# Reordering the input stage of a fused retention and gating block, and moving its loads in larger pieces

**Profiler page.** How to read it: one execution, slowest core, us unless ns; L and a number is a source line. 1 busy time by engine, 2 the same in 40 slices (tenths; PEclk the granted TensorE clock), 3 DMA queues, 4 the chain that set the end, 5 groups by cost and what they waited for, 6 DMA issues and landing times.

```text
span 846.4 us, 14911 instructions; the slowest of 8 cores (839.9 to 846.4 us)
## 1 busy us (share of the span) xinstructions
PE 787.5 (93%) x4672; PEld 429.8 (51%) x4672; DVE 441.1 (52%) x747; ACT 413.1 (49%) x888; POOL 326.7 (39%) x409
## 2 busy tenths in 40 slices
PE   0387889999999999999999999999999999999997
PEld 0244455766667566655544545444444444444443
DVE  0326647787887787764424458882112211111576
ACT  2597447758766867786646562222111111111444
POOL 1205513771675267337622236662434232211000
PEclk9999999999999999999999999999999999999999
DMA  8997491115211522651126113001332322210485
GB/s 168 214 210 181 64 162 27 38 40 99 39 42 36 93 49 36 107 103 43 26 63 140 51 20 82 1 1 50 82 93 50 101 50 50 50 51 1 174 297 225
DMA packets 50220, 72.08 MB, mean 85 GB/s; under 512 B 36448, under 2 KB 36832, under 8 KB 48736
## 3 DMA queue, kind: packets, MB, share of 16 engines
q0 software_dynamic: 5904, 29.66, 20.2%
q1 hardware_dynamic: 44096, 41.21, 17.1%
q10 hardware_dynamic: 144, 0.26, 0.1%
HBM read 84.00 MB, written 8.39 MB: 109 GB/s over the span
## 4 chain that ended last, share of the span: by engine, by line
PE 84%; DMA 6%; ACT 4%; DVE 2%; issue 2%; POOL 1%; SPq 1%; ACTq 0%; DVEq 0%; POOLq 0%
PE ps L351 57%; PE ps L512 10%; PE ps L652 7%; PE ps L555 5%; DMA sb_wm<-wm 3%; DMA sb_xs<-x 2%; PE ps L617 2%; PE ps L572 1%; PE ps L759 1%; ACT sb_junk L809 1%; DVE sb_rtmp L1168 1%; POOL sb_q L1459 1%; DVE sb_rtmp L1167 0%; ACT sb_hxT L835 0%; ACT sb_hxT L820 0%
## 5 line engine op out<-in xcount | busy, mean ns | idle before, releaser
L351 PE MATMUL ps<-sb_hxT,sb_w4s 128*128 128x512 bf16 x512 | 115.7, 379 | 0.1
L1411 DVE TENSOR_TENSOR sb_sga<-ps,sb_sga 128x512 f32<-128x512 f32 x32 | 22.1, 692 | 174.9 <-ACT sb_sgb L1079 174.9
L1078 ACT ACTIVATE sb_sga<-ps 128x512 f32<-128x512 f32 x32 | 19.1, 597 | 178.2 <-PE ps L351 178.2
L1589 POOL TENSOR_TENSOR sb_mT<-sb_sga,sb_sgb 128x512 bf16<-128x512 f32 x32 | 40.4, 1263 | 155.0 <-DVE sb_sgb L1412 155.0
L512 PE MATMUL ps<-sb_hxT,sb_wh 128*128 128x512 bf16 x384 | 89.7, 379 | 0.0
L351 PEld LDWEIGHTS ps<-sb_hxT,sb_w4s 128*128 128x128 bf16 x512 | 50.0, 98 | 60.4 <-issue 0.2
L1473 POOL TENSOR_TENSOR sb_qfb<-sb_q,sb_qdec 128x256 bf16<-128x256 bf16 x64 | 42.9, 670 | 85.9 <-DVE sb_kS L1206 64.6
L1459 POOL TENSOR_TENSOR sb_k<-sb_rtmp 128x512 bf16<-128x512 f32 x32 | 41.3, 1310 | 80.6 <-DVE sb_rtmp L1168 80.6
L555 PE MATMUL ps<-sb_hxT,sb_wh 128*128 128x512 bf16 x256 | 65.9, 386 | 0.0
L351 PE MATMUL ps<-sb_hxT,sb_wZ 128*128 128x512 bf16 x256 | 60.4, 379 | 1.1 <-ACT sb_szb L1069 0.3
L351 PE MATMUL ps<-sb_yaT,sb_w4s 128*128 128x512 bf16 x256 | 60.5, 379 | 0.0
(11 more groups left out here) (162 smaller groups left out, 1442.4 us busy)
## 6 DMA issues: line engine op xcount, KB each, us to landing
sb_xs<-x SPq DMA_DIRECT2D x32, 512.0 KB, 7.5
sb_wh<-wh POOLq DMA_DIRECT2D x16, 512.0 KB, 8.5
sb_w4s<-w POOLq DMA_DIRECT2D x8, 1024.0 KB, 8.2
y<-sb_xs SPq DMA_DIRECT2D x15, 512.0 KB, 4.0
sb_wm<-wm POOLq DMA_DIRECT2D x12, 512.0 KB, 17.5
sb_wst<-wout SPq DMA_DIRECT2D x8, 512.0 KB, 4.1
sb_wU<-wB POOLq DMA_DIRECT2D x1, 2048.0 KB, 15.9
sb_wV<-wB POOLq DMA_DIRECT2D x1, 2048.0 KB, 14.8
```

Source lines behind the costliest of these rows:

```text
L351: last = pe.matmul(out, l, r, start=(i == 0), stop=(i == len(pairs) - 1))
L1589: pool.tensor_tensor(out=mT[:, dtile, tb * 512:(tb + 1) * 512], in0=sga[n % 2][:], in1=sgb[n % 2][:], op=ALU.add).then_inc(m_done.sem, 1)
```

**Old kernel.**

| | us |
|---|---|
| median of the runs (847.18 to 849.09) | 847.84 |
| the profiled execution | 847.48 |
| its span on core 6, the slowest | 846.4 |
| the fastest core, 7 | 839.9 |
| PE busy in the span | 787.5 (93%) |
| DVE / ACT / POOL busy | 441.1 / 413.1 / 326.7 |

**Task.**

```python
# x (8, 2048, 1024), ctx (8, 256, 1024), f32; 4 heads of 256; chunks of 128 tokens; one layer
sh_x, sc_x, gt_x = ada_modulation(c[:, None, :], w_mod[l], b_mod[l])      # silu(c) @ w_mod + b_mod, split in 3
sh_c, sc_c, gt_c = ada_modulation(c_ctx[None, None, :], w_mod[l], b_mod[l])
hx = rms_norm(x, norm_g[l]) * (1.0 + sc_x) + sh_x
hc = rms_norm(ctx, norm_g[l]) * (1.0 + sc_c) + sh_c
kv_c = hc @ w_in[l][:, RET_QK:2 * RET_QK + RET_V]        # k and v of the context
s_f, s_b = context_states(kc_h, vc_h, lg_f, lg_b)        # decayed sums of k v^T over the context
q, k, v, z_a, u, v_g, z_b, g_a, g_b = split_columns(hx @ w_in[l])
qh, kh = axial_rope(qh), axial_rope(kh)
ret_f = retention_scan(qh, kh, vh, lg_f, state_f, True)
ret_b = retention_scan(qh[:, :, ::-1], kh[:, :, ::-1], vh[:, :, ::-1], lg_b, state_b, False)[:, :, ::-1]
y_a = head_group_norm(ret_f + ret_b, ret_norm_g).astype(dtype) * jax.nn.silu(z_a)
y_b = chunk_spatial_gating(u, v_g, mlp_ln_g, mlp_ln_b, mlp_ws, mlp_bs) * jax.nn.silu(z_b)
merged = jax.nn.sigmoid(g_a) * (y_a @ w_proj_a) + jax.nn.sigmoid(g_b) * (y_b @ w_proj_b)
out = rms_norm(x + gt_x * (merged @ w_out), final_norm_g)
```

**Modification.** What it does, part by part:

- **x in pairs.** The host lays x out as pairs of row tiles, so that a partition's two rows lie side by side, and one transfer brings two tiles (9 transfers for 4 + 4 + 1 pairs; the buffers `xs` hold 4 pairs). A partition's part of a transfer is 8 KB, before 4 KB.
- **Weights in pairs.** Modulation pieces are laid out two by two. Load 0 brings pieces 0 and 1, load 1 pieces 2 and 3, load 2 pieces 4 and 5, loads 3 and 4 pieces 6 and 7, load 5 pieces 8 and 9, load 6 pieces 10 and 11. Pieces 8 to 11 get buffers of their own (over `xs` and `xb`). The k and q weights of a head come in one transfer. POOL's wait for tile 5 becomes a wait for the third pair (tiles 4 and 5).
- **PE's order behind the loop.** The transposes of blocks 2, 3 and the context are split into two halves of four slices (for all tiles of the block), each with its own event, and V products are put around the halves. The k and q products take their slices in two halves too, and wait for each half of `hxT` by itself. The banks are assigned anew.
- **ACT's order.** The four rope tables are built ahead of the first tile's statistics instead of inside the loop. The hxT writes are split by halves, and statistics of later tiles stand between them. DVE's share of the writes becomes slices 4 and 5 of block 2, and 0, 1, 4 and 5 of block 3.
- **DVE's and POOL's order.** k of blocks 0 and 1 is rotated before q of both; the mask products stand between block 2 and 3 instead of at the end.
- **Modulation pieces 8 to 11** are multiplied between head 0's z products, and added to their bias between the state updates.
- **SP's order.** All later pairs of x and the context are issued before the first DMA transposes of k; pairs 4 to 7 can go at once behind piece 5's product.

```diff
-    x_d = dram_in("x", [N, D])
-    ctx_d = dram_in("ctx", [NCTX, D])
+    x_d = dram_in("x", [NT // 2, 128, 2, D])
+    ctx_d = dram_in("ctx", [128, 2, D])
     cT_d = dram_in("cT", [128, 8, 2])
-    wm_d = dram_in("wm", [12, 128, 2, 8, 128])
+    wm_d = dram_in("wm", [6, 128, 2, 2, 8, 128])
...
-    xs = [m.take(f"xs{i}", [128, D], F32) for i in range(4)]
+    xs = [m.take(f"xs{i}", [128, 2, D], F32) for i in range(2)]
...
-    wm = [m.take(f"wm{i}", [128, 2, 8, 128], BF16) for i in range(4)] + wm
+    wm = [m.take(f"wm{i}", [128, 2, 2, 8, 128], BF16) for i in range(2)] + wm
+    m = Cursor(nc, ya_at + 8192)
+    wm = wm + [m.take(f"wm{i}", [128, 2, 2, 8, 128], BF16) for i in range(4, 6)]
...
-    rope_units = [(h, b, s) for h, b in hb for s in "kq"]
+    qk_units = [(h, b, s) for h, b in hb for s in "kq"]
+    rope_units = [(0, 0, "k"), (0, 1, "k"), (0, 0, "q"), (0, 1, "q")] + qk_units[4:]
...
-    hx_dve = {0: (0, 2, 4, 6), 2: (0, 1), 3: (0, 1), 4: (0, 1, 4, 5)}
+    hx_dve = {0: (0, 2, 4, 6), 2: (4, 5), 3: (0, 1, 4, 5), 4: (0, 1, 4, 5)}
...
+    wm_load = [0, 0, 1, 1, 2, 2, 3, 4, 5, 5, 6, 6]
+    d_wm = [ev(f"d_wm{i}", [0], 16) for i in range(7)]
+    d_wh = {s: ev(f"d_wh{s}", heads, 16) for s in ("qk", 2, 3)}
...
+    def xtr_bank(b, kt):
+        return (4 if b == 2 or kt < 4 else 6) + kt % 4 // 2, (kt % 2) * (512 if b < 4 else 256)
...
+    def pe_hx(pe, b, p):
+        kts = range(4 * p, 4 * p + 4)
+        on_dve = [kt for kt in kts if kt in hx_dve[b]]
+        if on_dve:
+            pe.wait_ge(hxd_done.sem, hxd_done[b, on_dve[-1]])
+        pe.wait_ge(hxa_done.sem, hxa_done[b, 4 * p + 3])
+    def pe_xtr(pe, b, p):
+        rows = range(4 * b, 4 * b + 4) if b < 4 else range(16, 18)
+        if p == 0:
+            for t in rows:
+                pe.wait_ge(xb_done.sem, xb_done[t])
+        if b == 2 and p == 0:
+            pe.wait_ge(rope_mul.sem, rope_mul[0, 1, "k", 1])
+        elif b == 2:
+            pe_hx(pe, 2, 0)
+        elif b == 3 and p == 0:
+            pe_hx(pe, 2, 1)
+        elif b == 3:
+            pe.wait_ge(rope_mul.sem, rope_mul[0, 1, "q", 1])
+        else:
+            pe_hx(pe, 3, p)
+        for kt in range(4 * p, 4 * p + 4):
+            bank, at = xtr_bank(b, kt)
+            for i, t in enumerate(rows):
+                last = pe.transpose(psb(bank)[:, at + i * 128:at + (i + 1) * 128],
+                                    xb[t % 8][:, kt * 128:(kt + 1) * 128], ident[:])
...
+        for i in range(2):
+            if s == "k":
+                pe_hx(pe, b, i)
+            for half in range(2):
+                if i == 0:
+                    if (b, s) == (1, "q"):
+                        pe.wait_ge(ab_done.sem, ab_done[7])
+                    elif s == "q":
+                        pe.wait_ge(v_out.sem, v_out[0, b - 1, half])
+                    else:
+                        pe.wait_ge(rope_mul.sem, rope_mul[0, 2 * (b - 2), "q", 1])
+                for kt in range(4 * i, 4 * i + 4):
+                    last = pe.matmul(ps[bank + half][:], wh[:, w, kt, half * 128:(half + 1) * 128],
+                                     hxT[:, kt, b * 512:(b + 1) * 512], start=(kt == 0), stop=(kt == 7))
...
+            if b == 1:
+                pe.wait_ge(v_out.sem, v_out[0, 0, j])
+            elif j == 0:
+                pe.wait_ge(rope_mul.sem, rope_mul[0, b, "k", 1])
...
+            if h == 0 and c in (10, 9, 7, 6):
+                pe_mod(pe, {10: 8, 9: 9, 7: 10, 6: 11}[c])
...
             pe_first(pe, kt)
         pe_pair0(pe, 1, "q")
         pe_v0(pe, 0)
+        pe_xtr(pe, 2, 0)
         pe_v0(pe, 1)
-        for t in range(8, 12):
-            pe_xtr(pe, t)
+        pe_xtr(pe, 2, 1)
         pe_pair0(pe, 2, "k")
         pe_pair0(pe, 2, "q")
-        for t in range(12, 16):
-            pe_xtr(pe, t)
-        pe_v0(pe, 2)
+        pe_v0(pe, 2, [0])
+        pe_xtr(pe, 3, 0)
+        pe_xtr(pe, 3, 1)
+        pe_v0(pe, 2, [1])
         pe_pair0(pe, 3, "k")
         pe_pair0(pe, 3, "q")
-        for t in range(16, 18):
-            pe_xtr(pe, t)
-        pe_v0(pe, 3)
+        pe_v0(pe, 3, [0])
+        pe_xtr(pe, 4, 0)
+        pe_xtr(pe, 4, 1)
+        pe_v0(pe, 3, [1])
         pe_ctx0(pe, 0)
         pe_ctx0(pe, 1)
-        for j in range(8, 12):
-            pe_mod(pe, j)
...
+    def act_hx(act, b, p):
+        act.wait_ge(xtr_done.sem, xtr_done[b, p])
         w = 0 if b < 4 else 1
-        for kt in range(8):
+        for kt in range(4 * p, 4 * p + 4):
             if kt in hx_dve[b]:
                 continue
+            bank, at = xtr_bank(b, kt)
...
     def act_start(act):
         act.wait_ge(d_cT.sem, d_cT[0])
         act.activation(out=sc[:], in_=cT[:], func=AF.Silu).then_inc(sc_done.sem, 1)
+        for b in blocks:
+            act_rope(act, b)
         act.wait_ge(ss_set.sem, ss_set[0])
         for t in range(8):
             act_stat(act, t)
         act_hx0(act, 1)
         act_lg(act)
-        for b in blocks:
-            act_rope(act, b)
-            if b > 0:
-                act_hx0(act, 2 * b + 1)
-            act_decays(act, b)
+        act_decays(act, 0)
+        act_hx0(act, 3)
+        act_decays(act, 1)
+        act_hx0(act, 5)
+        act_decays(act, 2)
+        act_hx0(act, 7)
+        act_decays(act, 3)
         for t in range(8, 12):
             act_stat(act, t)
         act_v(act, 0, 0, 0)
         act_v(act, 0, 0, 1)
+        act_stat(act, 12)
+        act_hx(act, 2, 0)
         act_v(act, 0, 1, 0)
         act_v(act, 0, 1, 1)
-        act_hx(act, 2)
-        for t in range(12, 16):
+        act_hx(act, 2, 1)
+        for t in range(13, 16):
             act_stat(act, t)
-        act_hx(act, 3)
         act_v(act, 0, 2, 0)
+        act_hx(act, 3, 0)
+        act_hx(act, 3, 1)
         act_v(act, 0, 2, 1)
         for t in range(16, 18):
             act_stat(act, t)
-        act_hx(act, 4)
         act_v(act, 0, 3, 0)
+        act_hx(act, 4, 0)
+        act_hx(act, 4, 1)
...
         dve_rope(dve, 0, 0, "k")
+        dve_rope(dve, 0, 1, "k")
+        for t in range(8, 12):
+            dve_xb(dve, t)
         dve_rope(dve, 0, 0, "q")
-        dve_xb(dve, 8)
-        dve_xb(dve, 9)
-        dve_rope(dve, 0, 1, "k")
-        dve_xb(dve, 10)
         dve_rope(dve, 0, 1, "q")
-        dve_xb(dve, 11)
-        dve_hx(dve, 2)
+        dve_hx(dve, 2, 1)
+        dve_xb(dve, 12)
+        dve_xb(dve, 13)
         dve_rope(dve, 0, 2, "k")
-        for t in range(12, 16):
-            dve_xb(dve, t)
+        dve_xb(dve, 14)
+        dve_xb(dve, 15)
         dve_rope(dve, 0, 2, "q")
-        dve_hx(dve, 3)
+        dve_hx(dve, 3, 0)
+        dve_hx(dve, 3, 1)
+        dve_masks2(dve)
         dve_rope(dve, 0, 3, "k")
         for t in range(16, 18):
             dve_xb(dve, t)
         dve_rope(dve, 0, 3, "q")
-        dve_hx(dve, 4)
-        for j in range(8, 12):
-            dve_ab(dve, j)
-        dve_masks2(dve)
+        dve_hx(dve, 4, 0)
+        dve_hx(dve, 4, 1)
...
+            if h == 0 and c in (9, 8, 6, 5):
+                dve_ab(dve, {9: 8, 8: 9, 6: 10, 5: 11}[c])
...
+        at = slice(0, 2) if s == "qk" else s
+        pool.dma_start(out=wh[:, at], in_=wh_d[h, :, at]).then_inc(d_wh[s].sem, 16)
+    def pool_wm(pool, i):
+        pieces = [j for j in range(12) if wm_load[j] == i]
+        if i == 5:
+            pool.wait_ge(xb_done.sem, xb_done[11])
+        elif i == 6:
+            pool.wait_ge(xtr_done.sem, xtr_done[4, 1])
+        at = slice(0, 2) if len(pieces) == 2 else pieces[0] % 2
+        pool.dma_start(out=wm[pieces[0] // 2][:, at], in_=wm_d[pieces[0] // 2, :, at]).then_inc(d_wm[i].sem, 16)
...
     def pool_start(pool):
         pool.dma_start(out=ident[:], in_=ident_d).then_inc(d_ident.sem, 16)
-        pool_wh(pool, 0, 1)
-        pool_wh(pool, 0, 0)
+        pool_wh(pool, 0, "qk")
         pool_wm(pool, 0)
         pool.memset(ss[:], 0.0).then_inc(ss_set.sem, 1)
         pool.memset(mhalf[:], -0.5).then_inc(mhalf_set.sem, 1)
-        pool.wait_ge(d_xs[5].sem, d_xs[5][5])
-        for j in range(1, 8):
-            pool_wm(pool, j)
+        pool.wait_ge(d_xs[2].sem, d_xs[2][2])
+        for i in range(1, 5):
+            pool_wm(pool, i)
         pool_wh(pool, 0, 2)
-        for b in range(2):
-            for s in "kq":
+        for s in "kq":
+            for b in range(2):
                 pool_rope(pool, 0, b, s)
+        pool_wh(pool, 0, 3)
         pool_rope(pool, 0, 2, "k")
         pool_rope(pool, 0, 2, "q")
-        pool_wh(pool, 0, 3)
-        for j in range(8, 12):
-            pool_wm(pool, j)
+        pool_wm(pool, 5)
         pool_rope(pool, 0, 3, "k")
         pool_rope(pool, 0, 3, "q")
+        pool_wm(pool, 6)
...
-    def sp_x(sp, t):
-        src = x_d[t * 128:(t + 1) * 128, :] if t < NT else ctx_d[(t - NT) * 128:(t - NT + 1) * 128, :]
-        if t >= 8:
-            sp.wait_ge(xb_done.sem, xb_done[t - 8])
-        sp.dma_start(out=xs[t % 8][:], in_=src).then_inc(d_xs[t % 8].sem, 16)
+    def sp_x(sp, p):
```

(21 more changed lines are left out.)

141 lines of the change are left out of this document (47 added, 94 removed).

**Outcome.** Faster: a run takes 1.4% less time than it did.

The changed kernel took 836.82 us (median), the kernel before 847.92: 11.1 us or 1.3% faster by the medians. The ratio of the means is 0.986, 95% interval 0.9841 to 0.9879. The forecast was 836.6. Some executions, one of the changed kernel's four here at 977 us, had a die at a much lower clock, and all medians and ratios of this document leave them out.

A forecast was written before the change was run, and what follows sets the result against it. TensorE is busy almost throughout from head 0's z products, so only time ahead of them can be gained: -0.5 loop, -9.8 idle, -0.9 clock = -11.2, giving 836.3 on core 6, 836.6 us median; own range 833.5 to 839.5.

The forecast's parts named there:

- the rival of the late start: Start: x slips and the loop ends at about 66, +4 instead of -0.5; 841.1 us, chance 0.14.
- Loop, -0.5 predicted: Eight-step loop of the first two blocks: +2.4 late start, -3.6 ScalarE waits, +0.4 decay constants; -0.8, taken as -0.5 us.
- the -3.6 for ScalarE's lateness: Inside the loop: rope tables built earlier remove hxT waits of 2.3 + 1.3 us; 0.4 given back for decay constants.
- about 2.5 stay: TensorE ahead of z: of 12.3 us idle about 2.5 stay, a gain of 9.8 us (0.5 to 6 may stay).
- block 2's first half needs xb 8 to 11 ... PE waits about 1 us: Block 2's first transposes: TensorE, there at about 69.1, waits about 1 us for statistics and last scaling.
- the two share evenly by packet: Loads after modulation 5: V weights and first 1 MB of x share queues evenly, through in 6.2 us, near 60.
- Clock, -0.9 predicted: Blocks 1 to 3: with the long gap gone, half of 1.68 us; from -1.7 to +1.7, a second slow stretch.
- Behind z, +1.9 predicted: From z on: 1.90 us of modulation 8 to 11 moves from ahead of z to between its steps, net 0.
- the slower rival: Inside head 0's z steps: modulation pair 10, 11 lands late and TensorE waits; landing at 131 makes 850.6 us, chance 0.04.
- within 3 us: Sign in the changed profile: z near 105.5 and all cores within 3 us of each other.
- The faster-loads rival: Loading phase: larger packets load faster, every loop step earlier, little idle time stays; 832.4 us, chance 0.09.
- the ScalarE rival: Between 62 and 106 us: ScalarE becomes the bound, 6 of 12.3 us idle stay; 840.1 us, chance 0.12.

The follow-up runs named there:

- the second run of the change: The changed kernel run again with no edit, in the first group of runs: 835.58 us, ratio 0.9864.
- the 12 products: Changed kernel plus 12 128x512 products on TensorE between V of block 0 and block 2's transposes: 840.16 us the first time, 834.21 the second, beside the change.

**Why the prediction was right in time and wrong in steps.**

**Start.** POOL's further loads at 30.79 (27.47 + 3.2 predicted), tile 7's square at 36.35 (about 36), the first product at 41.31 (41.0). All three numbers hold, the last two by another way than mine. I let tile 7's square wait for the last byte of the last pair. On core 7 it waits for nothing:

```profile
27.66 1.06 ACT L825 ACTIVATE sb_junk<-sb_xs 128x1024 bf16<-128x1024 f32 x1 [3.89 <-DMA sb_xs<-x]
...
36.35 1.06 ACT L825 ACTIVATE sb_junk<-sb_xs 128x1024 bf16<-128x1024 f32 x1
```

The last pair lands 29.4 us after its issue at 3.9, at 33.3. What sets 36.35 is ScalarE's own row of six tiles' statistics, which begins only when the second pair, tiles 2 and 3, is there at 27.66 (tile 2's square stood at 22.57 on core 6 before). That the number came out is luck. Between 10 and 20 us the queues take even turns, 140 packets of queue 0 and 143 of queue 1, as the Trainium skill, DMA: Bandwidth & Descriptors, section Queues, rings and completion order, says. With piece 1 behind the wait the start is earlier and the end is not, so the late start is a true move that costs nothing, and the rival of the late start falls with it (q of block 1 at 60.27, not 66).

**Loop, -0.5 predicted, -1.8 measured.** The mis-sized term is the -3.6 for ScalarE's lateness: it counts the two waits and not the low clock behind the first. Core 6 before, timeline and the stretch 51:53:

```profile
49.69 0.61 PE L384 MATMUL ps<-sb_ident,sb_xb 128*128 128x128 bf16 x8 [2.32 <-ACT sb_hxT L820]
50.14 2.32 PE L435 MATMUL ps<-sb_hxT,sb_wh 128*128 128x512 bf16 x6
```

```profile
51.00:53.00 2.00, 2.00 (x24) 1.17 (x23) 0.32 (x2) 1.99 (x7) 0.00 (x0) 0.50 1.06 178
```

Six products take 2.32 us there and 1.46 elsewhere; with the next transposes (1.01 against 0.61) and products (1.69) that is some 1.5 us, and the 0.93 of the loop in the earlier trace rows was the sign of it. The experiment that puts the rope tables back measured 4.6 us for the loop instead of my 3.2 (3.6 - 0.4).

**Idle time of blocks 2 and 3, "about 2.5 stay".** The failed step is "block 2's first half needs xb 8 to 11 ... PE waits about 1 us". The wait was 3.73, and from q of block 1 to z TensorE stood 47.74 - (14.88 + 12.46 + 15.11) = 5.3 us. Two parts: TensorE came 1.7 us earlier (67.38 instead of 69.1: my walk began at 62, without the faster loop), and tile 11 came 1.0 us later, at 71.11 instead of 70.1. Where ScalarE waited for neither pair (core 3 of the second run of the change, all eight cores with the rope tables in the loop) the wait was still 1.57 to 1.60 us. So ScalarE's statistics alone make 1.6 of the 3.73, where I had 1, and the late pair the other 2.1.

The late pair goes against "the two share evenly by packet", by which the V weights and the first pair are through "near 60". Behind x's issue the turns were not even: 174 packets of queue 0 against 31 of queue 1 in 5 us. The pair was released at 63.16, with the second pair nearly written. Yet x as a whole came no later than before: tile 11 landed 11.6 us after its issue at 54.4 before (core 6), and its pair 12.7 us after 53.3 now (core 7), both near 66. But tile 8 alone had landed 8.1 us after 53.0, at 61.1, and ScalarE was free at 61.12 (63.16 - 2.04) in the change. So these 2 us look like the price of bringing two tiles in one transfer; no run here has single tiles in the new order, so that is argued and not shown.

The rest of the step held: the hxT waits of blocks 2 and 3 vanished, and without V between the halves, and the `v` copies moved with it, they are back (+6.2). V between the halves is not the only way: with banks of its own for V of block 1 and two more writes on VectorE it stood ahead for 0.8 us of hxT wait.

**Clock, -0.9 predicted.** Between q of block 1 and z it went the other way: the slow stretch of 1.7 us is gone and one of 2.5 came in its place, +0.8. It is the "second slow stretch" of the bound there, though the bound called it possible and the sum did not price it. The Trainium skill, TensorE: Matmul & The Clock Gate, section HAM oscillation — how this bites in real kernels, says that waits between groups of matmuls put the array back to its lower clock and that the next group pays; the trace agrees for the waits of 2.32, 4.36, 2.21 and 3.73 us shown here, and not for 10 of the 24 passes through the wait for `xb`, which kept the clock.

**Behind z, +1.9 predicted, 0.0 measured.** Two effects, both missed. Each modulation piece takes 0.40 us between z steps (118.83 to 119.23), 1.6 in all, but not all of it is added: from the first z product to the first q·k product core 0 needed 21.44 us before and 22.15 after, so +0.7 for all four. And core 6 before needed 22.24, with the slow first z products: 0.8 of slow clock net, now gone. The pair 10, 11, issued at 104.38 and used from 122.88 without a wait, ends the slower rival.

**Cores "within 3 us": 830.4 to 835.7.** Wrong. The modulation pieces no longer spread the cores, but the wait for `xb` and its clock do: the four slowest take 6.9 to 8.0 us from its end to block 2's k products, the two fastest 5.4 and 5.6. The loop spreads them too, q of block 1 stands between 58.3 and 61.4.

**Sum.** The loop gave 1.3 more than counted and the part behind z 1.9 more. The part between gave 3.7 less: 2.8 in idle time and 1.7 in the clock, less 0.8 that TensorE was busy shorter, which is not traced. That leaves 0.5 off in the span: steps of up to 3.7 us were wrong, and that they cancel is luck. The faster-loads rival at 832.4 is ruled out: 4 KB packets are no slower, and transfers of 1 MB move no more. Queue 0 wrote 0.79 MB between 45 and 50 us, 0.85 before, against the rule of the Trainium skill, DMA: Bandwidth & Descriptors, section Bandwidth, on transfers of 1 MiB. Of the ScalarE rival the place was right: 5.3 us of idle time stayed, not 6, with a slow clock. ScalarE's own work was about half of the long wait and the late x the other half, and the loop and z paid for it.

**What to carry to other kernels.**

Where a wait of the matmul engine goes, read the durations of the same shape behind it: if they are longer than elsewhere the wait has a second price, here 1.5, 1.7 and 1.6 us behind waits of 2.3, 4.4 and 2.2. A transfer issued behind a full queue is better timed from that queue's end (here 0.25 MB in the first 5 us), and of several issued at once the first may be released only when the second is nearly through. Two tiles in one transfer make the first of them wait for the second. Where the slowest of eight cores decides, ask what a wait does on the worst core: an edit that makes every core's loop longer, by 4.6 us on average, moved the time by 1.4, and 12 products whose results are overwritten took 1.8 off, though the intervals overlap in both cases.

**What the runs showed of the hardware that I had not expected.**

- A die at 0.81 of the clock. With the 12 products, core 3 on one chip (stretch 66:70) shows

```profile
66.00:70.00 4.00, 4.00 (x22) 2.13 (x20) 2.47 (x4) 3.63 (x11) 0.03 (x1) 0.81 0.75 225
```

  and takes 3.32 us for the 12 products that take 2.75 elsewhere. All four cores of the die show 0.81 from 66 to 74 us, the other four 1.00. That is between the levels of 1.2 and 2.4 GHz, with TensorE busy all the while. The Trainium skill, TensorE: Matmul & The Clock Gate, section Seeing it yourself, tells of a limit that takes a whole die to 13/16 of 2.4 GHz; 0.81 agrees with it, on cores 0 to 3 together. It tells of the limit as holding while three or more cores of a die multiply; here all eight did, 94% of the time, and on the other chips the mean clock of the change was 0.994 or more on every core.
- The queue of x moved 1.70 MB in 5.29 us with queue 0 all but empty (10 packets), against 0.25 MB in the 5 us before it. For these loads what else was queued mattered more than the packet size.
